# Spreading the gate projection over the second compression, two early turns, one-pass output turns and one load on another queue, in an eight-core decoder block

## The chip, the cores and the metric

The kernel runs on the eight cores of one Trainium2 chip, four on each of its two dies. Every core computes its own 128 rows of the output and nothing is exchanged. The time is the device time of the slowest core in microseconds (us). An engine is written as in the profile: PE is TensorE (PEld its weight loads), ACT is ScalarE, DVE is VectorE, POOL is GpSimd, SP is the queue that issues most transfers.

## What is computed

One decoder layer over 1024 tokens of width 1024. One projection of the normed input feeds a gated short convolution and a sparse attention of three branches, whose outputs are weighed with gates; then comes an output projection, a SwiGLU network and a last norm.

```python
def reference(x, norm1_g, w_in, conv_w, ..., norm_f_g):
    u = _rmsnorm(h, norm1_g[l])
    proj = u @ w_in[l]
    cb, cc, ch, q, kc, vc, ksl, vsl, kw, vw, g = jnp.split(proj, _split_points(), axis=-1)
    conv_out = _short_conv(cb, cc, ch, conv_w[l])
    gates = jax.nn.sigmoid(g.reshape(B, S, N_KV_HEADS, GQA, N_BRANCH))
    nsa_out = _nsa(qh, kvs(kc), kvs(vc), kvs(ksl), kvs(vsl), kvs(kw), kvs(vw), gates, ...)
    mixed = jnp.concatenate([_rmsnorm(conv_out, ...), _rmsnorm(nsa_out, ...)], axis=-1)
    h = h + mixed @ w_out[l]
    u2 = _rmsnorm(h, norm2_g[l])
    h = h + (jax.nn.silu(u2 @ w_gate[l]) * (u2 @ w_up[l])) @ w_down[l]
```

In `_nsa` the compressed branch takes blocks of 32 keys and values through a small network (`gelu(blk @ w1) @ w2`), once for the keys and once for the values. Each of the three branches is a masked softmax of scores times values; the result is the sum of the branches' outputs, each times its gate. There are 8 heads of 64 in 2 groups of 4.

## The kernel before

Each engine has a program written out by hand; semaphores tie them together, and every engine runs its own program strictly in its order. float32 products are made of three fast ones: a tile is split into `hi` (rounded, made on ACT or DVE) and `lo` (the remainder, made on POOL or DVE), and `mm3` (L950 to L954) issues hi*hi, hi*lo and lo*hi. `dense(stage, ...)` (from L1034) runs such a product over the pieces of a weight that come through a ring of buffers, and its argument `between` names work that is put ahead of a piece. The weights are raw pieces of 512 KB, loaded by SP in one fixed order as their buffers come free, and a buffer is free once the piece's `lo` is made.

The stages on PE, in order: keys and values of the first 384 tokens (`xA`, `ws`, L957 on) and of the other 640; the query projection `q`; `compress(0)` for the keys (16 float32 products of 256 columns in pairs of passes, L1079), turns of values and queries, `compress(1)` for the values; `hidden_turn(0)` (L1087); the gate projection `dense("g")`, 8 steps of 3 products with 24 columns; `second_product(0)` (L1098), which gives the compressed keys; `scores_selected(0)` (L1133). Then `dense("cc")`, `dense("ch")` and `dense("cb")`, the three convolution projections, with the scores of the four heads of each group put between their pieces, and in `ch` also `halo_sum(0)` (L1175), which adds two rows for the convolution's halo and waits for a copy by ACT.

DVE reads the scores (L1551: scale, mask, minimum) and ACT makes the exponentials (L815). The next scores reuse the same PSUM banks, so PE, DVE and ACT hand these back and forth. On ACT `compressed_hi(0)`, which waits for `second_product(0)`, stands ahead of `hidden(1)` (the gelu of the second compression, whose other half is `gelu(1)` on DVE, L1521 to L1529), and on DVE `gelu(1)` stands ahead of `masked_selected(0)`. The second set of scores, `scores_others(0)`, comes ahead of the second piece of `cc` and waits for `sel_read`, DVE's two reads of the first.

The values stage is a loop over 28 tiles (`kt`, 14 for each group of heads): `turn_probs(kt)` (4 transposes, L1201) puts probabilities in PSUM; ACT copies them to `pthi` (L851) and DVE makes `ptlo` (L1627); `values(kt)`, three tiles behind, multiplies both with the values (L1216, L1217). `values` keeps hi and lo of a value side by side, so its result has 128 rows per head: the product with the hi part and the product with the lo part, which are to be added. At a branch's end (six of them) ACT copies the sum to `osb` (L844), `folded` (L1225) multiplies it with `fold`, two stacked 64x64 unit matrices, which turns and adds it in one go, and DVE weighs it (`weighed`, L1640) and sums the branches (L1646, L1650). `weigh()` (L1573 to L1577) makes the weights from gates and row sums. After the loop come the output projection (`o00`, `o01`, `o10`, `o11`) and the network, whose weights are most of the bytes.

```python
            for kt in range(N_KT):
                probs_lo(kt)
                if kt == 1:
                    weigh()
```

## Time and profile before

| | before |
|---|---|
| median of 2 timed runs | 295.33 us (293.69 and 296.96) |
| the profiled execution | 293.18 us |
| its slowest core's span (core 4) | 291.2 us |
| spans of cores 0 to 7 | 290.6, 291.1, 289.4, 288.5, 291.2, 287.8, 287.7, 289.3 us |
| PE busy | 271.3 us, 93% |
| DVE busy | 207.9 us, 71% |
| ACT busy | 181.0 us, 62% |
| POOL busy | 75.7 us, 26% |
| moved by DMA | 64.22 MB |

The span runs from the first to the last instruction of a core; the profiled execution's own time is 1.98 us longer than it. Busy shares are averages over stages with different limits, and matmuls are pipelined, so PE's busy time is more than what it needs; the starts of its instructions show its pace. "PEclk" is the granted TensorE clock, 1.00 being 2.4 GHz and 0.50 being 1.2 GHz.

### The profile page before, as it was taken

To read this page: it belongs to the slowest core of one execution; us is meant where nothing else is said; L and a number is where in the kernel's file an instruction comes from. 1 tells how busy PE (TensorE), PEld (TensorE's weight loads), DVE (VectorE), ACT (ScalarE), POOL (GpSimd) and SP (SyncE) were. 2 spreads that over 40 slices of the span, in tenths; PEclk is the share of its full clock that TensorE was granted. 3 is DMA by queue.
4 is the path that set the end of the run, shared out by engine and by line. 5 is a ranking of instruction groups with operands and counts; after the bars stand their busy time and mean duration, and the time that the engine had idled before them with its cause. 6 is when DMAs were issued, how large, how long until landed. Compare 5 with 4: busy or idle time off the path is not lost.

```text
span 291.2 us, 4102 instructions; the slowest of 8 cores (287.7 to 291.2 us)
## 1 busy us (share of the span) xinstructions
PE 271.3 (93%) x1469; PEld 225.8 (78%) x1469; DVE 207.9 (71%) x314; ACT 181.0 (62%) x289; POOL 75.7 (26%) x62
## 2 busy tenths in 40 slices
PE   2999899999999999999999899899999999999692
PEld 2899799999889665566788687678888888889571
DVE  2799994212931576572878759999999989877834
ACT  5899132152026458646866877798878788675923
POOL 2000397368106575467457000000000000000000
PEclk9999999999999799999999999999999999999979
DMA  7995204898997996536777974999999999999201
GB/s 152 306 282 169 54 2 126 172 280 240 245 287 223 248 279 119 181 87 211 225 231 192 280 261 137 261 258 250 330 318 315 321 328 328 315 323 295 121 0 72
DMA packets 23636, 64.22 MB, mean 221 GB/s; under 512 B 3521, under 2 KB 6337, under 8 KB 23616
## 3 DMA queue, kind: packets, MB, share of 16 engines
q1 hardware_dynamic: 23328, 63.70, 75.1%
q8 instruction: 11, 0.18, 0.3%
q10 hardware_dynamic: 288, 0.27, 0.3%
q14 instruction: 9, 0.07, 0.1%
HBM read 60.81 MB, written 0.52 MB: 211 GB/s over the span
## 4 chain that ended last, share of the span: by engine, by line
PE 67%; DMA 10%; DVE 10%; issue 6%; ACT 5%; SPq 1%; ACTq 0%; DVEq 0%
PE psum L952 16%; PE psum L953 15%; PE psum L954 15%; DMA raw<-w_d 7%; PE psum L1079 5%; PE psum L1133 3%; DMA raw<-w_s 3%; DVE rstd L1403 2%; PE psum L1054 2%; PE psum L1201 2%; ACT probs L815 2%; PE psum L1216 2%; PE psum L1217 1%; PE psum L1225 1%; DVE ptlo L1627 1%
## 5 line engine op out<-in xcount | busy, mean ns | idle before, releaser
L694 ACT ACTIVATE rhi<-raw 128x1024 fp32r<-128x1024 f32 (+1 forms) x83 | 85.6, 1051 | 35.1 <-PE psum L954 17.1
L1377 DVE TENSOR_TENSOR rlo<-raw,rhi 128x1024 fp32r<-128x1024 f32 x70 | 82.5, 1219 | 7.5 <-ACT rhi L694 5.9
L595 POOL TENSOR_TENSOR rlo<-raw,rhi 128x1024 fp32r<-128x1024 f32 (+1 forms) x21 | 48.7, 2333 | 41.1 <-ACT rhi L694 27.7
L952 PE MATMUL psum<-rhi,vhi 128*128 128x512 f32 (+1 forms) x96 | 36.4, 380 | 1.3 <-issue 1.3
L954 PE MATMUL psum<-rhi,vlo 128*128 128x512 f32 (+1 forms) x96 | 35.7, 372 | 0.0
L953 PE MATMUL psum<-rlo,vhi 128*128 128x512 f32 (+1 forms) x96 | 35.7, 372 | 0.0
L1627 DVE TENSOR_TENSOR ptlo<-psum,pthi 128x512 fp32r<-128x512 f32 (+1 forms) x28 | 18.7, 686 | 9.8 <-ACT pthi L851 9.6
L952 PEld LDWEIGHTS psum<-rhi,vhi 128*128 128x128 f32 x96 | 18.1, 188 | 5.1 <-ACT vhi L895 2.1
L815 ACT ACTIVATE probs<-probs,nmax 128x1024 f32<-128x1024 f32 (+2 forms) x24 | 18.4, 768 | 5.7 <-DVE nmax L1551 5.7
L851 ACT ACTIVATE pthi<-psum 128x512 fp32r<-128x512 f32 (+1 forms) x28 | 16.3, 604 | 8.7 <-PE psum L1201 8.6
L952 PE MATMUL psum<-xBhi,wshi 128*128 128x320 f32 x64 | 20.3, 317 | 0.9 <-DVE xBlo L1397 0.9
L954 PEld LDWEIGHTS psum<-rhi,vlo 128*128 128x128 f32 x96 | 18.1, 188 | 3.3
L952 PE MATMUL psum<-rhi,hhi 128*128 128x512 f32 x44 | 18.0, 408 | 2.8 <-issue 2.8
L953 PEld LDWEIGHTS psum<-rlo,vhi 128*128 128x128 f32 x96 | 18.1, 189 | 2.9
L954 PE MATMUL psum<-xBhi,wslo 128*128 128x320 f32 x64 | 19.8, 309 | 0.0
L953 PE MATMUL psum<-xBlo,wshi 128*128 128x320 f32 x64 | 19.8, 309 | 0.0
L1424 DVE TENSOR_TENSOR tmp<-psum,rstd 128x640 f32<-128x640 f32 (+1 forms) x10 | 6.8, 707 | 15.7 <-PE psum L954 15.7
L953 PE MATMUL psum<-rlo,hhi 128*128 128x512 f32 x44 | 17.9, 406 | 0.0
L954 PE MATMUL psum<-rhi,hlo 128*128 128x512 f32 x44 | 17.7, 402 | 0.0
L1201 PE MATMUL psum<-ident,probs 128*128 128x128 f32 (+1 forms) x112 | 16.4, 273 | 0.0
L1201 PEld LDWEIGHTS psum<-ident,probs 128*128 128x128 f32 (+1 forms) x112 | 13.4, 141 | 2.9 <-DVE ptlo L1627 0.4
L952 PE MATMUL psum<-rhi,xohi 128*128 128x512 f32 (+1 forms) x40 | 15.6, 391 | 0.0
(240 smaller groups left out, 598.9 us busy)
## 6 DMA issues: line engine op xcount, KB each, us to landing
raw<-w_gate SPq DMA_DIRECT2D x22, 512.0 KB, 13.0
raw<-w_up SPq DMA_DIRECT2D x22, 512.0 KB, 12.3
raw<-w_d SPq DMA_DIRECT2D x22, 512.0 KB, 19.2
raw<-w SPq DMA_DIRECT2D x8, 512.0 KB, 6.4
raw<-w_o SPq DMA_DIRECT2D x8, 512.0 KB, 6.3
raw<-x_b SPq DMA_DIRECT2D x8, 320.0 KB, 6.9
raw<-w_s SPq DMA_DIRECT2D x8, 256.0 KB, 6.1
raw<-w_q SPq DMA_DIRECT2D x4, 512.0 KB, 8.1
```

The lines of the kernel that those rows point to most:

```text
L595: pool.tensor_tensor(dst, raw_of(p, n), as_f32(hi), ALU.subtract).then_inc(lo_pool, 1)
L694: act.activation(dst, raw_of(p, n), ACT.Copy).then_inc(w_hi, 1)
L815: ins = act.activation(probs[n][:, c0:c0 + cn], probs[n][:, c0:c0 + cn], ACT.Exp, scale=-1.0, bias=nmax[:, n, br:br + 1], accum_out=rsum[: ...
L851: act.activation(pthi[kt % NPT][0:rows, :], psum[0:rows, turn_bank(kt), :], ACT.Copy).then_inc(pt_hi, 1)
L952: pe.matmul(out, s_hi, m_hi_, start=start, stop=False)
L953: pe.matmul(out, s_hi, m_lo_, start=False, stop=False)
L954: return pe.matmul(out, s_lo, m_hi_, start=False, stop=stop)
L1079: ins = pe.matmul(psum[0:NB, 4 + n, 0:CMP_HID], blk[n][:, lp, :], raw[RAW_SLOT[p]][:, CMP_HID * q:CMP_HID * (q + 1)], start=lp == 0, stop= ...
L1133: ins = pe.matmul(psum[:, 2 * g + b, 0:cn], q_[rows, j, :], key[rows, part, c0:c0 + cn], start=q_ is qhi and part == 0, stop=q_ is qlo)
L1201: ins = pe.transpose(psum[0:rows, turn_bank(kt), P * j:P * (j + 1)], probs[n][:, col:col + rows], ident[:, :])
L1377: dve.tensor_tensor(dst, raw_of(p, n), as_f32(hi), ALU.subtract).then_inc(lo_dve, 1)
L1627: dve.tensor_tensor(ptlo[kt % NPT][0:rows, :], psum[0:rows, turn_bank(kt), :], as_f32(pthi[kt % NPT][0:rows, :]), ALU.subtract).then_inc(p ...
```

## The change

Five edits stand in the diff. (1) The gate projection is no longer a run of its own: its 8 steps of 3 small products stand behind the last 8 of the 16 products of `compress(1)`, and `second_product(0)` moves behind `scores_selected(0)`. (2) In `ch`, `halo_sum(0)` moves from ahead of the first piece to ahead of the second, behind `scores_others(2)`. (3) The turns of tiles 0 and 1 move ahead of the last piece of `cb`, and `weigh()` on DVE from tile 1 to tile 4. (4) `folded` turns `osb` with the unit matrix (`pe.transpose`, 128 columns) in place of the product with `fold`; hi and lo halves stay apart in `parts`, DVE weighs and sums them with four instructions for each branch, and one add at a group's end joins them. `fold` and its making on POOL are gone. (5) The first load of `ws` is issued from ACT's queue, ahead of `g1`, and ACT splits it ahead of its wait for `g1`.

```diff
             for p in RAWS[:EARLY]:
-                load(p)
+                if p != ("ws", 0):
+                    load(p)
...
+            act.dma_start(raw_of(("ws", 0), 4 * P), a["w_s"][0]).then_inc(raw_in[RAW_SLOT[("ws", 0)]], 16)
             act.dma_start(g1[:, :], a["g1"]).then_inc(g1_in, 16)
...
             act.activation(inv_f[:, :], eps[:, :], ACT.Sqrt)
+            hi(("ws", 0))
             act.wait_ge(g1_in, 16)
...
+            def gate_step(k):
+
+                c = slice(NGATE * k, NGATE * (k + 1))
+                ins = mm3(psum[:, 6, 0:NGATE], own_hi(k), own_lo(k), rhi[ring_slot(g_piece)][:, c],
+                          rlo[ring_slot(g_piece)][:, c], k == 0, k == KD - 1)
+                if k == KD - 1:
+                    ins.then_inc(w_used, 1)
...
-                    ins.then_inc(w1_used, 1)
+                        if n == 1 and lp == LP // 2 - 1:
+
+                            pe.wait_ge(vt_hi, len(V_UNITS))
+                            pe.wait_ge(vt_lo, len(V_UNITS))
+                            wait_lo(pe, ("r", g_piece))
+                        if q == 3:
+                            ins.then_inc(w1_used, 1)
+                        if n == 1 and LP // 2 <= lp < LP // 2 + KD:
+                            gate_step(lp - LP // 2)
...
-            pe.wait_ge(vt_hi, len(V_UNITS))
-            pe.wait_ge(vt_lo, len(V_UNITS))
-            dense("g", psum[:, 6, :], own_hi, own_lo)
-            second_product(0)
-
...
             scores_selected(0)
+            second_product(0)
             pe.wait_ge(g_exp, 1)
...
-            def after_selected():
-                scores_selected(2)
+            def after_others():
+                scores_others(2)
                 halo_sum(0)
...
-                  between=[(0, after_selected), (1, lambda: scores_others(2)),
+                  between=[(0, lambda: scores_selected(2)), (1, after_others),
...
+            def first_turns():
+                turn_probs(0)
+                turn_probs(1)
+
+            pe.wait_ge(halo_ok, 1)
+            dense("cb", psum[:, 7, :], own_hi, own_lo, between=[(1, lambda: halo_sum(1)), (3, first_turns)])
...
-                    ins = pe.matmul(psum[:, OUT_BANK[g], HD * j:HD * (j + 1)], osb[:, g % 2, P * j:P * (j + 1)],
-                                    fold[:, :], start=True, stop=True)
+                    ins = pe.transpose(psum[:, OUT_BANK[g], P * j:P * (j + 1)], osb[:, g % 2, P * j:P * (j + 1)],
+                                       ident[:, :])
...
+                for j in range(GQA):
+                    n = GQA * u_ + j
+                    acc, o_, w = parts[:, u_, j, :], psum[:, OUT_BANK[gr], P * j:P * (j + 1)], wgt[:, n, col:col + 1]
+                    if br == 0:
+                        ins = dve.tensor_scalar(acc, o_, w, None, ALU.mult)
+                    else:
+                        ins = dve.scalar_tensor_tensor(acc, o_, w, acc, ALU.mult, ALU.add)
+                ins.then_inc(o_part, 1)
                 if br == 2:
...
-                if kt == 1:
+                if kt == 4:
                     weigh()
```

How PE's program moves around the gates. Before, from the end of `compress(1)` (its products read `blk_v`) to the scores; rows of the gates' eight equal steps stand once:

```order
L1079 MATMUL psum<-raw_149,blk_v 126x256 x4
L1087 MATMUL psum<-ident,hid 128x126 x2
L952 MATMUL psum<-rhi_121,xohi 128x24
L953 MATMUL psum<-rlo_125,xohi 128x24
L954 MATMUL psum<-rhi_121,xolo 128x24
L1098 MATMUL psum<-hidT,w2k 128x63 x4
L1133 MATMUL psum<-ksel,qhi 128x512 x4
L1133 MATMUL psum<-ksel,qlo 128x512 x2
```

Of the change, the same place; of the eight steps the last stands:

```order
L1084 MATMUL psum<-raw_148,blk_v 126x256
L947 MATMUL psum<-rhi_120,xohi 128x24
L948 MATMUL psum<-rlo_124,xohi 128x24
L949 MATMUL psum<-rhi_120,xolo 128x24
L1100 MATMUL psum<-ident,hid 128x126 x2
L1141 MATMUL psum<-ksel,qhi 128x512 x4
L1141 MATMUL psum<-ksel,qlo 128x512 x2
L1111 MATMUL psum<-hidT,w2k 128x63 x4
```

The products with 24 columns now follow one product of the compression each, and the second product of the keys (`hidT`, `w2k`) stands behind all the scores of `ksel` (12 products before it where there were none).

How DVE's program moves in the middle of the values loop, where two branches of the first head group end. Before:

```order
L1627 TENSOR_TENSOR ptlo_108<-psum,pthi_104 128x512
L1640 TENSOR_TENSOR parts<-psum,wgt 128x256
L1646 TENSOR_TENSOR nsa<-parts 128x256
L1627 TENSOR_TENSOR ptlo_109<-psum,pthi_105 128x512
L1640 TENSOR_TENSOR parts<-psum,wgt 128x256
L1650 TENSOR_TENSOR nsa<-nsa,parts 128x256
L1627 TENSOR_TENSOR ptlo_110<-psum,pthi_106 128x512
```

And of the change:

```order
L1641 TENSOR_TENSOR ptlo_107<-psum,pthi_103 128x512
L1661 SCALAR_TENSOR_TENSOR parts<-psum,wgt,parts 128x128 x4
L1641 TENSOR_TENSOR ptlo_108<-psum,pthi_104 128x512
L1661 SCALAR_TENSOR_TENSOR parts<-psum,wgt,parts 128x128 x4
L1665 TENSOR_TENSOR nsa<-parts 128x256
L1641 TENSOR_TENSOR ptlo_109<-psum,pthi_105 128x512
```

Two instructions of 256 columns at each branch's end became four of 128, and one of the two instructions that read and write SBUF alone (`nsa`) is gone.

## Rows read from the trace of the kernel before

**Rows 1.** Engine windows, core 4: PE, PEld, DVE, ACT, POOL busy, PEclk, DMA share, GB/s
```profile
170.00:180.00 10.00, 10.00 (x51) 7.60 (x50) 6.12 (x12) 7.30 (x12) 0.00 (x0) 1.00 0.50 164
210.00:220.00 10.00, 10.00 (x46) 8.29 (x45) 9.96 (x10) 7.62 (x9) 0.00 (x0) 1.00 1.00 320
```

**Rows 2.** The chain that ended last, core 4, from 182 us: start, us, what
```profile
250.78 21.27 DMA raw<-w_d
```

**Rows 3.** Timeline, core 4, around 175 us: start, us, engine, line, operation
```profile
175.32 2.35 DVE L1377 TENSOR_TENSOR rlo<-raw,rhi 128x1024 fp32r<-128x1024 f32 x2
...
181.29 4.90 SPq L501 DMA_DIRECT2D raw<-w_d  x3
```

**Rows 4.** Timeline, core 4, the start; in brackets the idle time before
```profile
1.18 0.42 SPq L501 DMA_DIRECT2D raw<-w_s  x1
...
12.62 0.56 DVE L1403 TENSOR_TENSOR rstd<-rstd,sq 128x384 f32<-128x384 f32 x1 [0.37 <-ACT sq L724]
```

**Rows 5.** Timeline, core 4, the gate projection and what follows
```profile
92.47 0.26 PE L952 MATMUL psum<-rhi,xohi 128*128 128x24 f32 x1
...
95.15 1.46 PE L1098 MATMUL psum<-hidT,w2k 128*128 128x63 f32 x8
...
101.92 0.56 PE L1133 MATMUL psum<-kwc,qhi 64*128 64x320 f32 x4
```

**Rows 6.** Timeline, core 4, one step of the values loop on PE
```profile
146.35 0.48 PE L1216 MATMUL psum<-pthi,vsel 128*128 128x512 f32 x1
...
146.91 0.60 PE L1201 MATMUL psum<-ident,probs 128*128 128x128 f32 x4
147.26 0.47 PE L1216 MATMUL psum<-pthi,vsel 128*128 128x512 f32 x1
```

**Rows 7.** Timeline, core 3, the same place as rows 5
```profile
95.28 1.08 PE L1098 MATMUL psum<-hidT,w2k 128*128 128x63 f32 x8
96.29 0.73 PE L1133 MATMUL psum<-ksel,qhi 64*128 64x512 f32 x4
...
97.55 0.40 PE L1133 MATMUL psum<-ksel,qlo 64*128 64x512 f32 x2
...
101.49 0.56 PE L1133 MATMUL psum<-kwc,qhi 64*128 64x320 f32 x4 [1.03 <-DVE nmax L1551]
```

**Rows 8.** PE windows of 2 us, core 4: PE busy, PEclk, DMA share, GB/s
```profile
96.00:98.00 2.00, 2.00 (x11) 0.50 1.05 172
...
272.00:274.00 2.00, 0.31 (x3) 1.00 0.25 102
...
276.00:278.00 2.00, 2.00 (x8) 0.65 0.02 8
278.00:280.00 2.00, 2.00 (x6) 0.50 0.00 0
```

**Rows 9.** Timeline, core 4, the first halo sum
```profile
116.56 1.02 PE L1175 MATMUL psum<-halo_in,fold 4*2 4x512 f32 x2 [0.71 <-ACT halo_in L831]
...
117.50 0.50 PE L952 MATMUL psum<-rhi,xohi 128*128 128x512 f32 x1
```

**Rows 10.** Timeline, core 4, the loop's first tiles
```profile
138.09 1.91 PE L1201 MATMUL psum<-ident,probs 128*128 128x128 f32 x16
...
142.73 0.50 PE L1216 MATMUL psum<-pthi,vsel 128*128 128x512 f32 x1 [0.49 <-DVE ptlo L1627]
```

**Rows 11.** Timeline, core 4, a branch's end on PE
```profile
149.60 1.00 PE L1225 MATMUL psum<-fold,osb 128*128 128x64 f32 x8
...
150.44 0.60 PE L1201 MATMUL psum<-ident,probs 128*63 128x128 f32 x4
```

**Rows 12.** Timeline, core 4, DVE in the loop
```profile
156.34 0.42 DVE L1640 TENSOR_TENSOR parts<-psum,wgt 128x256 f32<-128x256 f32 x1
...
156.79 1.75 DVE L1646 TENSOR_TENSOR nsa<-parts 128x256 f32<-128x256 f32 x1
...
165.99 1.64 DVE L1656 SCALAR_TENSOR_TENSOR mlo<-psum,gmix,mhi 128x128 fp32r<-128x128 f32 x6 [0.34 <-ACT mhi L860]
```

More of the change, by code:

```diff
@@ L241, in hymba_block @@
         ident = small("ident", [P, P])
-        fold = small("fold", [P, HD])
         fold2 = small("fold2", [P, HALO])
@@ L607, in _ @@
             pool.memset(ident[:, :], 0.0).then_inc(own_pool, 1)
-            pool.memset(fold[:, :], 0.0).then_inc(own_pool, 1)
-            pool.wait_ge(own_pool, 2)
+            pool.wait_ge(own_pool, 1)
             pool.affine_select(out=ident[:, :], in_=ident[:, :], compare_op=ALU.not_equal, fill=1.0, base=0,
                                pattern=[[-1, P]], channel_multiplier=1).then_inc(consts, 1)
-            pool.affine_select(out=fold[:, :], in_=fold[:, :], compare_op=ALU.not_equal, fill=1.0, base=0,
-                               pattern=[[-1, HD]], channel_multiplier=1).then_inc(own_pool, 1)
-            pool.wait_ge(own_pool, 3)
-            pool.affine_select(out=fold[:, :], in_=fold[:, :], compare_op=ALU.not_equal, fill=1.0, base=-HD,
-                               pattern=[[-1, HD]], channel_multiplier=1).then_inc(consts, 1)
             for d in range(2):
@@ L663, in _ @@
             pool.tensor_tensor(u2[:, :], u2[:, :], taps[0][:, :], ALU.mult).then_inc(own_pool, 1)
+            pool.wait_ge(own_pool, 7)
+            pool.tensor_tensor(conv[:, :], conv[:, :], u1[:, :], ALU.add).then_inc(own_pool, 1)
             pool.wait_ge(own_pool, 9)
-            pool.tensor_tensor(conv[:, :], conv[:, :], u1[:, :], ALU.add).then_inc(own_pool, 1)
-            pool.wait_ge(own_pool, 11)
             pool.tensor_tensor(conv[:, :], conv[:, :], u2[:, :], ALU.add).then_inc(conv_sum, 1)
@@ L715, in x_split @@
                 act.activation(dst, raw_of(p, tn), ACT.Copy, scale=g1[:, k:k + 1]).then_inc(x_hi, 1)
-                if part == "A":
+                if part == "A" and k:
                     hi(("ws", k))
@@ L1069, in _ @@
             dense("q", psum[:, 0, :], own_hi, own_lo)
+            g_piece = pieces_of("g")[0]
+            def gate_step(k):
[4 more added lines that the diff above has]
+                    ins.then_inc(w_used, 1)
             def compress(n):
@@ L1153, in _ @@
             pe.wait_ge(k_lo, len(K_UNITS))
-            pe.wait_ge(consts, 5)
+            pe.wait_ge(consts, 4)
             scores_selected(0)
+            second_product(0)
             pe.wait_ge(g_exp, 1)
@@ L1176, in halo_sum @@
                           stop=True).then_inc(halo_mm, 1)
-            def after_selected():
-                scores_selected(2)
+            def after_others():
+                scores_others(2)
                 halo_sum(0)
             dense("ch", psum[:, 5, :], own_hi, own_lo, psum[0:2 * HALO, 4, :],
-                  between=[(0, after_selected), (1, lambda: scores_others(2)),
+                  between=[(0, lambda: scores_selected(2)), (1, after_others),
                            (2, lambda: scores_selected(3)), (3, lambda: scores_others(3))])
-            pe.wait_ge(halo_ok, 1)
-            dense("cb", psum[:, 7, :], own_hi, own_lo, between=[(1, lambda: halo_sum(1))])
             def turn_probs(kt):
@@ L1237, in _ @@
             for kt in range(N_KT):
-                turn_probs(kt)
+                if kt >= 2:
+                    turn_probs(kt)
                 if kt >= LAG:
@@ L1639, in weighed @@
                     dve.wait_ge(wgt_ok, 1)
-                dve.tensor_tensor(parts[:, u_, br, :].rearrange("p (h d) -> p h d", d=HD),
-                                  psum[:, OUT_BANK[gr], 0:GQA * HD].rearrange("p (h d) -> p h d", d=HD), w,
-                                  ALU.mult).then_inc(o_part, 1)
-                o = nsa[:, GQA * HD * u_:GQA * HD * (u_ + 1)]
-                if br == 1:
-                    dve.wait_ge(o_part, gr + 1)
-                    did(dve.tensor_tensor(o, parts[:, u_, 0, :], parts[:, u_, 1, :], ALU.add))
+                else:
+                    dve.wait_ge(o_part, gr)
+                col = (SEL, WIN, CMP)[br]
+                for j in range(GQA):
[3 more added lines that the diff above has]
+                        ins = dve.tensor_scalar(acc, o_, w, None, ALU.mult)
+                    else:
+                        ins = dve.scalar_tensor_tensor(acc, o_, w, acc, ALU.mult, ALU.add)
+                ins.then_inc(o_part, 1)
                 if br == 2:
                     dve.wait_ge(o_part, gr + 1)
-                    settle()
-                    dve.tensor_tensor(o, o, parts[:, u_, 2, :], ALU.add).then_inc(o_done, 1)
+                    dve.tensor_tensor(nsa[:, GQA * HD * u_:GQA * HD * (u_ + 1)].rearrange("p (h d) -> p h d", d=HD),
+                                      parts[:, u_, :, 0:HD], parts[:, u_, :, HD:2 * HD], ALU.add).then_inc(o_done, 1)
             def mixed_lo(n):
```

8 lines of the change are left out of this document (3 added, 5 removed).

## The prediction

> **What bounds the kernel now.** The share of busy time by engine puts PE first (93%), so I read where PE stops and what restarts it: first the engine windows, then SP's queue, the chain, and the timelines of the four places that the change touches. The last hundred microseconds are full twice over. From about 181 us PE issues one product after the other and the transfers run at 320 GB/s with a DMA share of 1.00 [rows 1]; the chain names one transfer of the last weights for 21 us [rows 2]. Nothing in the change touches that stretch. What it can do is begin earlier: between 170 and 180 us the DMA share is only 0.50 [rows 1], because SP waits until DVE has made the next remainders, at 175.32 us, before it may load again; the loads that fill the rest of the run start at 181.29 us [rows 3]. So whatever PE and DVE gain or lose before 181 us moves the end by about as much, and DVE's place at 175 to 183 us counts as much as PE's. I make the sum for core 4, the slowest of the profiled execution, at four places.
>
> **The start (the first load of `ws` on ACT's queue).** SP issues the first `ws` at 1.18 us, behind another load, and an issue takes 0.42 [rows 4]. Now `ws` goes at once on ACT's queue and every later load of SP one place, 0.42 us, earlier; `g1` goes one issue later, and ACT does the two splits in the other order, so PE's first product needs both of them done and starts no earlier. DVE is the bound of this stage once it has its data: after the last wait for a load, 0.37 us ahead of 12.62 us [rows 4], it has no gap. The gain lies between nothing (the transfers limited by bandwidth, not by issue) and 0.42; I take 0.3, near the 0.37 that DVE waits. On ACT's queue the table load stands behind the added issue and has more than a microsecond to spare.
>
> **The gates.** In a run of their own the 24 small products take from 92.47 to 95.15 us, 0.112 us each [rows 5]. 24 columns need a tenth of that; the price is the weight load, which a narrow product can't cover. What a narrow product costs among wide ones is in the values loop: a step of 0.91 us holds two wide products and four turns [rows 6]; less two times 0.23, the four cost 0.45, again 0.11 each. Only one load hides behind a wide product, and the wide product that follows has its own load uncovered. A step of the new order is one product of `compress(1)` (two passes, which hide one load) and three gate products: 3 x 0.112 are added, 8 times, 2.7 us. So spreading moves the cost into the compression and saves none of it. Its bounds are 0 and 2.7 saved; I take 0.
>
> The Trainium skill, "TensorE: Matmul & The Clock Gate", section on the weight load, says that PE pulls weight loads ahead of products in flight, so that the next tile's weights load while this one's product runs. If that reached several loads deep the three gate loads would vanish behind the compression's passes and 2.7 us with them; by the row above the sum has 0.
>
> What does change is the order behind. `second_product(0)` now comes after the 12 score products of `scores_selected(0)`, which take from 96.29 to 97.55 us and two products of 0.23 more, 1.5 us at full clock [rows 7]. PE's own total stays. But ACT runs `hidden(1)` only behind `compressed_hi(0)`, and DVE runs `masked_selected(0)` only behind `gelu(1)`, so the chain second product, copy, gelu, reading of scores, `scores_others(0)` starts 1.5 us later. Before, on a core at full clock it already ends last: on core 3 PE waits 1.03 us for DVE's reading before 101.49 us [rows 7]. So there the step costs 1.5 us, and PE waits some 2.6 us. On core 4 part of this was paid in another coin: behind the run of narrow products its granted clock was 0.50 (1.2 GHz) at 96 to 98 us [rows 8], so the product and scores took longer, and `scores_others(0)` started 6.77 us behind the second product's start (95.15 to 101.92 [rows 5]) where core 3 needs 6.21 (95.28 to 101.49 [rows 7]): 0.56 more. With the wide passes between the gates I expect no fall there: 1.5 less 0.56 is a **loss of 1.0 us**. Behind it PE and DVE alternate without slack, so nothing gives it back. SP's loads of `ch` wait for the end of `compress(1)` and go 2.7 us later; they are used 10 us after, so this hides.
>
> **The halo sum.** PE waits 0.71 us for ACT's copy, the halo sum starts at 116.56, and the first piece of `ch` at 117.50 [rows 9]. Moved behind `scores_others(2)`, its 0.94 us are still paid, and the wait, 0.71 to 0.9 with the engine's hand-over, goes, since ACT's copy is then 3 us old. I take **0.85 saved**.
>
> **The early turns.** The loop begins with PE waiting for the first `ptlo`: above all 0.49 us ahead of 142.73 [rows 10], because `weigh()` holds DVE there. From the first turn at 138.09 to there [rows 10] are 4.64 us; PE issues 24 transposes at 0.112 and 4 wide products at 0.23 in them, 3.6 us, so 1.0 is waiting. With tiles 0 and 1 turned ahead of the last piece of `cb` their remainders are made behind its products. The turns themselves still cost their 0.9. At tile 4 `weigh()` stands against a lead of three tiles, 2.7 us, of which copy and remainder take about half, and it just fits: 0.9 saved, bounds 0.4 and 1.0.
>
> **The output turns.** The fold of a branch takes 0.84 us, 149.60 to 150.44 [rows 11]; four turns take 0.45 [rows 6], so six branches give PE 2.3 us. The bill goes to DVE. One weighing of 256 columns is 0.42 to 0.45; four of 128 I price by six of that shape with PSUM input in 1.64 us [rows 12], 0.27 each, 1.1 us for a branch (bounds 0.8 and 1.4). For a head group: before 3 x 0.42 and 2 x 0.43, 2.1; now 3.3 and one add, 3.7. In the first group DVE gains one thing: its add of two SBUF tiles took 1.75 us instead of 0.43 [rows 12], while POOL was at work on remainders, and only one such add is left.
>
> The Trainium skill, "SBUF — State Buffer", section on the shared port pair, says that a DVE instruction with two SBUF inputs blocks fully while a GpSimd instruction that reads SBUF holds the pair. The 1.75 us row agrees.
>
> So through the first group PE's gains (0.9 and three times 0.39) arrive nearly whole at the convolution's product on DVE, 1.3 us. Behind that ACT is last (copy, square root, six scaled copies), which shifts but doesn't shrink. Then the added 0.65 us of the branch that ends at tile 26 stands right ahead of the last `ptlo`, which the output projection waits for: 0.6 of the 1.3 is left. The last two branches are folded within `o00`; PE saves 0.8 there, but DVE has 4 x 0.27 twice and one add to do before it makes the next remainders (the 175.32 us row), against 1.8 us before, and it comes out 0.1 ahead. **Loop and early turns together: 0.7 saved**, of 3.2 that PE alone would have; bounds -0.6 and 2.0.
>
> **Sum.** -0.3 +1.0 -0.85 -0.7 = -0.85 us on the profiled 293.18: 292.3. The two timed runs before, 293.69 and 296.96, lie above it; adding the 0.5 us to the nearer one gives **292.8 us** as the time to expect, 2.5 below the median of 295.33.
>
> **Rivals.**
> *The weight loads hide.* If the gates cost nothing inside the compression, the whole chain starts 2.7 us earlier: 290.1. For it: one load does hide behind each wide product. Against it: rows 6. Chance 0.10.
> *DVE doesn't eat the turns' gain.* If four small weighings cost no more than 0.8 us for a branch and the tail at 175 us has room, the loop gives 2.0 instead of 0.7: 291.5. Against it: DVE is 9.96 of 10 us busy behind [rows 1]. Chance 0.17.
> *Slower.* The new wait of about 2.6 us ahead of `scores_others(0)` lets the clock fall. On core 4 PE was busy 0.31 of 2 us at 272 to 274, and at 276 to 280 the clock was 0.65 and 0.50 [rows 8]; that costs 0.7 and 1.0, 1.7 us together. The slowest of eight cores decides, so one core is enough. With the first loss at its full 1.5 and the loop's gain at its lower bound (DVE behind in the loop) this gives 292.8 + 0.5 + 1.7 + 1.3 = 296.3. It decides from a wait of some 2.5 us on. Against it: the fall behind the run of narrow products goes. Chance 0.20.
> *The forecast*: 0.53.
>
> **Numbers.** The range goes to the slower rival's 296.3 and, below, to 289.8, which takes in the hidden loads with a little more from the loop. A measurement of this kernel can tell about 2% (5.9 us) from no change. None of the cases reaches that alone; below 289.4 I give 0.05, above 301.2 0.02, within 0.93.
>
> **What the profile would show.** In `compress(1)` a step with gate products of 0.77 us against 0.43 without (0.43 in both: the first rival). A PE wait for DVE's `nmax` of 2 to 3 us ahead of the first `kwc` scores, and the granted clock behind it. No wait ahead of the halo sum. Tile 0's values without a wait. Turns of `osb` in 0.45 us, DVE's four weighings in 1.1 us, one `nsa` add for a head group. I would be wrong if the wait ahead of `scores_others(0)` were below 1.5 us, if DVE's weighings were much off 0.27, or if the last transfers didn't start earlier when DVE's remainders at 175 us do.

## The result and the profile after

| | before | after |
|---|---|---|
| median of the timed runs | 293.78 us (42 runs) | 295.70 us (43 runs) |
| ratio after to before, 95% interval | | 1.0063, 1.0043 to 1.0082 |
| the profiled execution | 293.18 us | 294.35 us |
| its slowest core's span | 291.2 us (core 4) | 292.5 us (cores 0 and 5) |

The changed kernel is 0.63% slower, about 1.9 us. That is inside the forecast range and inside 2%, but the forecast was a gain of 0.85 us: the sign was wrong. (The 295.33 us shown ahead of the prediction was the median of two runs only.)

The page of the kernel after, of its slowest core, core 5: span, busy times, clock by fortieths, and the chain of waits.

```profile
span 292.5 us, 4069 instructions; the slowest of 8 cores (287.8 to 292.5 us)
...
PE 268.1 (92%) x1445; PEld 222.8 (76%) x1445; DVE 210.4 (72%) x330; ACT 181.1 (62%) x289; POOL 75.3 (26%) x59
...
PEclk9999999999999979999999999999999999999979
...
PE 72%; DVE 9%; DMA 9%; ACT 5%; issue 4%; ACTq 0%; DVEq 0%
```

PE's busy time fell from 271.3 to 268.1 us and DVE's rose from 207.9 to 210.4, as the diff makes it, and yet the end is later. Two fortieths show a lower clock: the last but one, as before, and the fifteenth, at 102 to 110 us (before it was the fourteenth, behind the narrow products of the gates). So the whole question is where PE stood. I cut the run at PE instructions that both kernels have and took the mean over eight cores of each stretch (differences of starts in PE's timelines):

| stretch on PE, us | before | after |
|---|---|---|
| start of `compress(1)` | 85.80 | 86.20 |
| from there to the first `kwc` scores | 16.48 | 17.67 |
| to the first values (`pthi`, `vsel`) | 38.26 | 38.95 |
| to the convolution's turn | 21.52 | 20.16 |
| to the output projection | 10.01 | 10.51 |
| to the turn of `h` | 12.53 | 12.49 |
| the network's first turn of `glu` stands at | 205.12 | 206.50 |
| from there to the start of PE's last instruction | 78.08 | 77.58 |

The loop's first part won 1.36 us, and the part up to the output projection gave 0.50 back. The start lost 0.40, the order behind the gates 1.19, and the stretch with the halo sum, which had to gain about 1.2 (0.85 for the halo sum and 0.4 ahead of the first values), lost 0.69. The last stretch, in which nothing was changed, is no constant: it ranges from 76.8 to 80.9 us over the cores of before and from 76.2 to 80.0 over those of the change, and in both profiles the slowest cores are those in which it is longest.

**The start.** Timeline of the kernel after, core 5; ACTq is ACT issuing a transfer, `g<-g` is the load of `g1`.

```profile
1.18 0.45 ACTq L739 DMA_DIRECT2D g<-g  x1
...
4.86 0.63 ACT L687 ACTIVATE wshi<-raw 128x512 fp32r<-128x512 f32 x1 [1.71 <-DMA raw<-w_s]
...
6.70 0.61 ACT L708 ACTIVATE xAhi<-raw,g 128x384 fp32r<-128x384 f32 x1 [1.21 <-DMA g<-g]
7.37 1.65 PE L967 MATMUL psum<-xAhi,wshi 128*128 128x384 f32 x4 [7.37 <-ACT xAhi L708]
```

The first product waits for `g1`, 4 KB, which now lands 5.5 us after its issue (4.6 to 6.3 over the cores). In the mean of the cores PE starts at 7.38 us, before at 5.34.

**The gates and the order behind them.** Timeline of the kernel after, core 5, PE: the last step of the compression with gates, and what follows; compare [rows 5, 7].

```profile
94.67 0.68 PE L1084 MATMUL psum<-raw,blk_v 128*126 128x256 f32 x2
94.99 0.36 PE L947 MATMUL psum<-rhi,xohi 128*128 128x24 f32 x1
...
95.43 0.43 PE L1100 MATMUL psum<-ident,hid 126*128 126x126 f32 x2
95.80 0.73 PE L1141 MATMUL psum<-ksel,qhi 64*128 64x512 f32 x4
...
97.39 1.10 PE L1111 MATMUL psum<-hidT,w2k 128*128 128x63 f32 x8
...
103.62 0.90 PE L1141 MATMUL psum<-kwc,qhi 64*128 64x320 f32 x4 [2.75 <-DVE nmax L1565]
104.29 0.50 PE L1141 MATMUL psum<-kwc,qlo 64*128 64x320 f32 x2
```

A step takes 0.76 us (94.67 to 95.43). The wait for DVE's reading is 2.75 us, and the scores behind it are slow: four products of 320 columns take 0.67 us (103.62 to 104.29). The windows say why. PE windows of 2 us, core 5: PE busy, PEclk, DMA share, GB/s; [rows 8] were such windows of before.

```profile
100.00:102.00 2.00, 0.86 (x4) 1.00 0.98 242
102.00:104.00 2.00, 0.38 (x2) 0.85 0.92 293
104.00:106.00 2.00, 2.00 (x13) 0.50 1.01 274
106.00:108.00 2.00, 2.00 (x8) 0.79 0.99 340
108.00:110.00 2.00, 2.00 (x16) 1.00 0.99 283
```

The clock falls to 0.50 (1.2 GHz) behind the wait. It does so in all eight cores; in cores 6 and 7 for some 2 us longer. Within the spread gates it falls nowhere, where before it fell behind the run of narrow products in five cores (core 4 of them in [rows 8]).

**The halo sum.** Core 5, PE: no wait ahead of it where [rows 9] had 0.71 us.

```profile
122.61 1.02 PE L1184 MATMUL psum<-halo_in,fold 4*2 4x512 f32 x2
123.56 0.51 PE L947 MATMUL psum<-rhi,xohi 128*128 128x512 f32 x1
```

**The loop.** Core 5, PE: the early turns, the first values, a folded branch, and further on two waits.

```profile
141.37 1.03 PE L1207 MATMUL psum<-ident,probs 128*128 128x128 f32 x8
142.16 0.48 PE L1229 MATMUL psum<-pthi,vsel 128*128 128x512 f32 x1
...
150.79 0.60 PE L1238 MATMUL psum<-ident,osb 128*128 128x128 f32 x4
151.23 0.60 PE L1207 MATMUL psum<-ident,probs 128*63 128x128 f32 x4
...
162.16 0.51 PE L1229 MATMUL psum<-pthi,vsel 128*128 128x512 f32 x1 [1.00 <-DVE ptlo L1641]
...
172.68 0.50 PE L1229 MATMUL psum<-pthi,vcc 63*128 63x512 f32 x1 [0.89 <-DVE ptlo L1641]
```

The same stretch on DVE, core 5, with POOL's remainders beside it and SP's load of the last weights:

```profile
156.50 4.72 POOL L595 TENSOR_TENSOR rlo<-raw,rhi 128x1024 fp32r<-128x1024 f32 x2
...
158.68 1.11 DVE L1661 SCALAR_TENSOR_TENSOR parts<-psum,wgt,parts 128x128 f32<-128x128 f32 x4
159.83 1.68 DVE L1665 TENSOR_TENSOR nsa<-parts 128x256 f32<-128x256 f32 x1
...
170.92 1.11 DVE L1659 TENSOR_SCALAR parts<-psum,wgt 128x128 f32<-128x128 f32 x4
171.95 0.67 DVE L1641 TENSOR_TENSOR ptlo<-psum,pthi 63x512 fp32r<-63x512 f32 x1
175.48 2.36 DVE L1661 SCALAR_TENSOR_TENSOR parts<-psum,wgt,parts 128x128 f32<-128x128 f32 x8 [2.86 <-PE psum L1238]
...
178.22 2.35 DVE L1391 TENSOR_TENSOR rlo<-raw,rhi 128x1024 fp32r<-128x1024 f32 x2
...
183.50 4.90 SPq L500 DMA_DIRECT2D raw<-w_d  x3
```

Four turns of a branch take 0.44 us (150.79 to 151.23; the fold took 0.84 [rows 11]) and the first values start with no wait. But both later waits of PE are for remainders that stand behind DVE's weighings, the first of them also behind `nsa`, which takes 1.68 us here. That one instruction makes the cores differ: over the eight cores it takes 0.42 to 2.59 us, and the stretch from the first values to the convolution's turn is in each core 18.98 or 18.99 us plus its length. So DVE sets this stretch, and the one add that is left costs 0.75 us more in the mean than the 0.42 that it takes alone. The remainders of the late weights stand at 178.22 us (175.32 [rows 3]), and the loads that fill the rest of the run at 183.50 (181.29 [rows 3]).

### The profile page after: what moved, and what is told of

It is laid out like the page before. It is cut to its first block, busy times and chain, and to the rows that moved or that the text cites. A ratio compares the mean times of both kernels' runs of the same rounds, so it can differ in the third digit from the quotient of the medians.

```text
span 292.5 us, 4069 instructions; the slowest of 8 cores (287.8 to 292.5 us)
## 1 busy us (share of the span) xinstructions
PE 268.1 (92%) x1445; PEld 222.8 (76%) x1445; DVE 210.4 (72%) x330; ACT 181.1 (62%) x289; POOL 75.3 (26%) x59
## 4 chain that ended last, share of the span: by engine, by line
PE 72%; DVE 9%; DMA 9%; ACT 5%; issue 4%; ACTq 0%; DVEq 0%
PE psum L947 17%; PE psum L948 16%; PE psum L949 16%; DMA raw<-w_d 7%; PE psum L1084 5%; PE psum L1141 4%; PE psum L1207 3%; PE psum L1049 2%; DMA g<-g 2%; DVE rlo L1391 2%; DVE parts L1661 2%; PE psum L1229 2%; PE psum L967 1%; PE psum L1230 1%; DVE ptlo L1641 1%
## 5 line engine op out<-in xcount | busy, mean ns | idle before, releaser
L947 PE MATMUL psum<-rhi,xohi 128*128 128x512 f32 (+1 forms) x40 | 16.8, 421 | 0.0
```

The source lines that it names most:

```text
L947: pe.matmul(out, s_hi, m_hi_, start=start, stop=False)
```

## The experiments

Each ratio is to the kernel before, run on the same chip; four kernels went together each time: the runs named x_ on one chip, those named z_ on a second, y_gates and those named w_ on a third. The change itself was not among them; its 1.0063 is from the runs of the result. The stretches are the table's, as means over the cores of one profiled execution. The last of them must be compared with care: from the first turn of `glu` on, the means are 76.3 to 76.8 us on the first two chips and 77.6 to 78.6 on the third.

**x_order: the old order alone**

```diff
-            scores_selected(0)
             second_product(0)
+            scores_selected(0)
```

> The change with one edit undone: the keys' second product stands ahead of the first scores again; the gates stay spread over the compression. Theory (the order makes the loss: the second product comes 1.5 us later, PE then waits 2.75 us for DVE ahead of the first kwc scores, and behind that wait all eight cores run at half clock for 3 to 5 us): the product waits about 0.5 us for ACT's copy of the turned hidden tile, the first kwc scores start 16.5 us behind the start of the second compression instead of 17.67, no core's clock falls behind them, and the loop over tiles starts 2.7 us earlier; total 2.7 us less than the change. Rival (DVE's four weighings per branch make the loss): nothing is gained in total, since the loop's end is bound by DVE.

Measured: 0.9953 (0.9921 to 0.9985), 289.86 us against 291.59. Two lines, and the kernel is faster than before; against the 1.0063 of the change that is 1.1%, some 3.2 us, where 2.7 was expected. Core 5, PE:

```profile
97.65 1.08 PE L1111 MATMUL psum<-hidT,w2k 128*128 128x63 f32 x8 [0.67 <-ACT hidT L782]
...
103.85 0.56 PE L1141 MATMUL psum<-kwc,qhi 64*128 64x320 f32 x4 [1.01 <-DVE nmax L1565]
```

The wait is 1.01 us, and the clock stays at 1.00 in all eight cores. From `compress(1)` to the `kwc` scores it takes 16.79 us in place of 17.67, and from there to the values 37.11 in place of 38.95. So the order itself is worth 0.88, and what followed from it 1.8, 2.7 us in the stages.

**x_filler: the wait kept, but PE kept at work in it**

```diff
+            def with_filler():
+                pe.wait_ge(cc_lo, 1)
+                for _ in range(24):
+                    pe.matmul(psum[:, 4, 256:512], qhi[:, 0, :], ksel[:, 0, 0:256], start=True, stop=True)
+                scores_others(0)
...
-                  between=[(1, lambda: scores_others(0)), ...
+                  between=[(1, with_filler), ...
```

> The change with 24 products of 256 columns into an unused part of PSUM put into PE's wait ahead of the first kwc scores; their result is read by nobody. Theory (half of the loss at this place is the clock that falls behind the wait): the kwc scores start as late as in the change, 17.7 us behind the start of the second compression, but no core's clock falls, and the tiles' loop starts 1.6 us earlier than in the change; total 1.6 us less. Rival (the clock has no part): nothing changes, or it is slower by what the added products take.

Measured: 1.0005 (0.9983 to 1.0026). The `kwc` scores start no earlier (17.70 us behind `compress(1)`), but the stretch behind them falls from 38.95 to 37.12. Core 5, timeline and one window:

```profile
101.50 3.02 PE L1174 MATMUL psum<-ksel,qhi 128*128 128x256 f32 x24
104.45 0.56 PE L1141 MATMUL psum<-kwc,qhi 64*128 64x320 f32 x4
```

```profile
104.00:106.00 2.00, 2.00 (x19) 1.00 0.84 215
```

Twenty-four useless products buy 0.58% (1.0063 to 1.0005, about 1.7 us). The start of the scores is the same and the clock is 1.00 in all eight cores, so the 1.83 us in the stretch are the price of the fallen clock and of nothing else. That settles the cause of the larger part. (The 0.58% compares ratios of two chips; the intervals don't overlap.)

**x_start: the load of `ws` back on SP's queue**

```diff
-                if p != ("ws", 0):
-                    load(p)
+                load(p)
...
-            act.dma_start(raw_of(("ws", 0), 4 * P), a["w_s"][0])...
```

> The change with one edit undone: the first load of ws is issued by SP again and split behind g1. Theory (g1, now second on ACT's queue, lands 5.5 us behind its issue instead of 3.0, so the first product starts at 7.4 us instead of 5.3): the first product is back at 5.3 us, but DVE takes most of the difference up, so the second compression starts 0.4 us earlier; total 0.4 us less than the change. Rival (the start is worth its whole 2 us): 2 us less.

Measured: 1.0021 (0.9992 to 1.0051); the first product at 5.37 us, `compress(1)` at 85.80 instead of 86.20. More came back than the 0.40 that was expected: 0.42%, 1.2 us. In this profile the clock fell behind the 2.75 us wait in five cores, not eight, which shortens that stretch to 38.08; that the start's edit did that isn't shown. Core 0, one of the three without a fall:

```profile
102.00:104.00 2.00, 0.00 (x0) 1.00 1.11 315
104.00:106.00 2.00, 1.41 (x13) 1.00 0.91 244
```

PE did nothing from 102 to 104 us, and the clock stayed at 1.00. So the same wait lets the clock fall in most cores and not in each.

**x_both: both undone**

> The change with both undone, so that the spread gates, the moved halo sum, the early turns and the output turns are left. Theory: 3.1 us less than the change, so about 1.2 us faster than the kernel before. Rival (the output turns lose on DVE what PE gains): not faster than the kernel before.

Measured: 0.9926 (0.9899 to 0.9953). Within the intervals the two effects add, and what is left of the change is a gain of 2.2 us, 1 us more than expected.

**z_g1first: x_order, with `g1` issued ahead of `ws` on ACT's queue**

```diff
-            act.dma_start(raw_of(("ws", 0), 4 * P), a["w_s"][0])...
             act.dma_start(g1[:, :], a["g1"]).then_inc(g1_in, 16)
+            act.dma_start(raw_of(("ws", 0), 4 * P), a["w_s"][0])...
```

> x_order (the kernel with the order behind the gates restored) with g1 issued ahead of the first w_s on ACT's queue instead of behind it. Theory A (g1, 4 KB in small pieces, lands late because the packets of w_s stand ahead of it on the same queue): g1 lands 3 us after its issue as in before, the first product starts at 5.4 to 5.9 us instead of 7.5, and the ratio is that of x_both, 0.992 to 0.994. Rival B (any two loads on ACT's queue at that time are slow together, or w_s lands late in turn): the first product at 7 us or later, ratio 0.995 or more.

Measured: 0.9944 (0.9918 to 0.9971), the first product at 7.16 us, where x_order has 7.48: no difference in the time. Neither expectation fits whole. The view of DMA issues (KB, us to landing) for core 5 and the first 10 us, of the change and then of z_g1first:

```profile
raw<-w_s ACTq DMA_DIRECT2D x1, 256.0 KB, 4.1
g<-g ACTq DMA_DIRECT2D x1, 4.0 KB, 5.5
```

```profile
raw<-w_s ACTq DMA_DIRECT2D x1, 256.0 KB, 3.8
g<-g ACTq DMA_DIRECT2D x1, 4.0 KB, 2.7
```

`g1` lands late because of its place (5.5 us second, 2.7 first, 2.9 alone on that queue before). But `ws` in second place lands late in turn (ACT's split of it starts at 4.96 us on core 0 and at 6.48 on core 4) and holds the first product in `g1`'s stead. Behind 4 KB on ACT's queue it lands 3.8 to 6.2 us after its issue over the cores; before, issued at the same time on SP's queue behind the 192 KB of an `x_a`, it took 2.9 to 3.8. What stands ahead of it doesn't explain that. SP's further loads, which are now issued 0.5 us earlier beside it, may; no run tested it, and the cause stays open. The Trainium skill, "DMA: Bandwidth & Descriptors", section on queues, rings and completion order, says that each DMA engine consumes the descriptors of one issuer's queue in ring order; the 5.5 us behind 256 KB agree.

**y_gates: before, with the gates spread and nothing else**

```diff
             hidden_turn(0)
-            dense("g", psum[:, 6, :], own_hi, own_lo)
             second_product(0)
...
+                        if n == 1 and LP // 2 <= lp < LP // 2 + KD:
+                            gate_step(lp - LP // 2)
```

> The kernel before with the gates' steps spread over compress(1) and nothing else: the second product stays ahead of the scores. Theory from the profiles: spreading costs and saves PE nothing (the stretch from compress(1) to the second product's neighbours stays at 9.7 to 9.9 us), takes away the fall of the clock behind the run of narrow products (1.2 GHz for some 2 us in 5 of 8 cores of the kernel before), and uncovers the wait for hidT (0.67 us in x_both) that the gates used to cover. So the kwc scores start 16.8 us behind compress(1) in all cores (before: 15.93 to 17.94, mean 16.48), and the ratio is 0.999 to 1.002. Rival (the narrow products' weight loads hide between wide ones): 14.5 us or less, ratio 0.993 or below.

Measured: 1.0024 (0.9980 to 1.0067), no difference. Seven cores take 16.62 to 16.83 us to the `kwc` scores, and the clock is 1.00 in all eight from 94 to 106 us, so the burst was what lowered it before. Of the kernel before, the three cores whose clock stayed at 1.00 take 15.94 us: at full clock spreading costs 0.7 us here, the wait for `hidT`, and the clock that no longer falls pays for it in the mean. One core takes 17.78 us with its clock at 1.00. DVE, core 3:

```profile
97.52 1.58 DVE L1536 TENSOR_TENSOR hid<-hid 126x256 f32<-126x256 f32 x1
...
99.46 0.43 DVE L1540 TENSOR_TENSOR hid<-hid 126x256 f32<-126x256 f32 x1
```

The same kind of instruction takes 1.58 and 0.43 us. The first shows what `nsa` shows at 159.83 us above: two inputs in SBUF, beside POOL at work. It ends at 99.10 us, 0.28 behind the end of POOL's remainder (98.82), and `nsa` at 161.51, 0.29 behind POOL's at 161.22; so does the 1.75 us row of [rows 12] (158.54 and 158.26). Each took as long as POOL's instruction still ran.

**z_nofold: x_both with the output turns undone, on PE and on DVE**

```diff
-                    ins = pe.transpose(psum[:, OUT_BANK[g], P * j:P * (j + 1)], osb[:, g % 2, P * j:P * (j + 1)],
-                                       ident[:, :])
+                    ins = pe.matmul(psum[:, OUT_BANK[g], HD * j:HD * (j + 1)], osb[:, g % 2, P * j:P * (j + 1)],
+                                    fold[:, :], start=True, stop=True)
```

> x_both with the output turns undone (product with fold, DVE's weighing in one instruction of 256 columns, its add in SBUF for each branch). By my prediction's working DVE eats most of what PE gains: PE loses 2.3 us here, DVE gets back 3.2, and the time is 0.3 us above x_both, ratio 0.993 to 0.995; in the stages, the values loop up to the turn of the convolution is 1.2 us longer and the stretch from there to the output projection 0.5 to 0.6 shorter. Rival (PE sets the loop, DVE's extra work is hidden): 2 us or more above x_both, ratio 0.999 or above, and no shorter stretch behind the convolution's turn.

Measured: 0.9958 (0.9929 to 0.9987), above x_both's 0.9926, with intervals that overlap. The stretch to the convolution's turn grows by 0.6 us (19.96 to 20.56; 1.2 was expected). The next one falls from 10.51 to about 9.5 in six cores and rises to 11.37 in two, where the clock fell. Core 2, one wait and two windows:

```profile
166.05 1.45 PE L1243 MATMUL psum<-fold,osb 128*128 128x64 f32 x8 [1.05 <-ACT osb L844]
```

```profile
164.00:166.00 2.00, 0.74 (x2) 1.00 0.94 272
...
168.00:170.00 2.00, 2.00 (x7) 0.50 0.96 344
```

At full clock the output turns are a small loss, 0.4 us (DVE's 1.0 against PE's 0.6). In the time they are a gain or nothing. One reason can be the clock: with the old form it fell in this stretch in 5 of 24 cores (two here, two of before, one of y_gates), while the new form takes 10.5 us in all 64 cores of the eight runs that have it unchanged. That this makes the time is not shown, as the mean turn of `glu` stands at 202.68 us here and at 202.89 in x_both. DVE does eat PE's gain. All eight cores have the wait of 1.05 to 1.08 us; the two whose clock fell have another of 0.41 to 0.42 us shortly ahead of it, but x_both has the same pair and takes 10.51 us in every core. Why these two fell stays open.

**z_noearly: x_both with the early turns and `weigh()` as before**

```diff
-                if kt >= 2:
-                    turn_probs(kt)
+                turn_probs(kt)
...
-                if kt == 4:
+                if kt == 1:
                     weigh()
```

> x_both with the early turns undone and DVE's weigh() back at tile 1. By the prediction's working the loop's first tiles wait 0.9 us for their remainders: ratio 0.995 to 0.996, 0.9 us above x_both, with a wait for ptlo ahead of the first tiles' values. Rival (the turns only move, and the wait goes to a later tile): no more than 0.3 us above x_both, ratio 0.992 to 0.9935.

Measured: 0.9960 (0.9935 to 0.9985). The values start 0.40 us later and the stretch behind them is 0.27 longer (20.23 against 19.96): 0.7 us in all, of the 0.9 expected.

**z_best: x_both, and the keys' chain inside the compression**

```diff
                             gate_step(lp - LP // 2)
+                        if n == 1 and lp == 11:
+                            hidden_turn(0)
+                        if n == 1 and lp == 14:
+                            second_product(0)
...
             compress(1)
-            hidden_turn(0)
-            second_product(0)
             scores_selected(0)
```

> x_both, and inside the second compression the turn of the first hidden tile stands behind step 11 and the keys' second product behind step 14, so both lie beside work and neither waits. In x_both PE waits 0.67 us for hidT and 1.03 us for DVE's reading ahead of the first kwc scores. If the chain second product, copy, gelu, reading of scores is what ends last there, it starts 1.3 us earlier: the kwc scores stand some 15.3 to 15.7 us behind the start of compress(1) in place of 16.79, no clock falls, and the ratio to the kernel before is about 0.988 (1.3 us below x_both). Rival (the gates and scores themselves, not the chain, set the place; or the narrow products closer together let the clock fall): 16.4 or more, ratio 0.992 or above.

Measured: 0.9908 (0.9873 to 0.9943), 288.51 us against 291.13. Faster than before by 0.9% (1.2% was expected), and than the change by 1.5% (both against before). The scores start 16.02 us behind `compress(1)`, 0.77 earlier and not 1.3: ACT's exponential of the gates stands ahead of the copy of the compressed keys, and waits for the last gate step.

**w_a, w_ac, w_acd: three more steps on DVE, each on top of the last**

```diff
-OUT_BANK = [6, 1, 0, 6, 1, 6]
+OUT_BANK = [6, 1, 0, 6, 1, 0]
...
-                for g in groups_ending(kt - LAG - 2):
-                    weighed(g)
+                if kt == N_KT - 2:
+                    return
+                for q in ((kt - 1, kt) if kt == N_KT - 1 else (kt,)):
+                    for g in groups_ending(q - LAG - 2):
+                        weighed(g)
```

```diff
+                if n == 0:
+                    gelu_end(0)
+
+            def gelu_end(n):
+                hd = hid[0:NB]
                 dve.wait_ge(tanh_out, n + 1)
...
             masked_selected(0)
+            gelu_end(1)
```

```diff
+            w_lo(("r", LATE))
+            Made.r = LATE + 1
             for kt in range(N_KT - LAG - 2, N_KT):
                 for g in groups_ending(kt):
                     weighed(g)
```

> z_best, and DVE makes the last tile's remainder ahead of the fourth branch's four weighings instead of behind them (the last branch takes PSUM bank 0, so that its products don't wait for these weighings). In z_best PE waits 0.89 us for that remainder, behind 1.12 us of weighing. If the weighings there are what the output-turn edit costs, the last values start 0.9 us earlier, the stretch from the convolution's turn to the output projection is 9.6 us instead of 10.51 in all cores, DVE's tail (the weighings of the last two branches, the remainders of the output weights) starts as much earlier, and the ratio to the kernel before falls by 0.003 to 0.988. Rival (DVE only shifts its work, another wait takes the place): 10.2 us or more, ratio 0.990 to 0.991.

> w_a, and DVE reads the first selected scores ahead of the last instruction of gelu(1). In z_best PE waits 1.18 us ahead of the first kwc scores for this reading, 0.85 us of which DVE spends on the hyperbolic tangent's return and gelu's end. If that chain on DVE sets the place, the kwc scores start 0.85 us earlier (15.2 us behind the start of compress(1) instead of 16.02), nothing behind them is later, and the ratio falls by another 0.003 to 0.985. Rival (gelu's end comes late in turn and the second hidden turn waits): the stretch from kwc scores to the first values grows from 37.1 us by as much, and the time is that of w_a.

> w_ac, and DVE makes the first remainder of the late output weights ahead of the last two branches' weighings, in a gap of 2.8 us in which it waits for PE's turns. If DVE's unbroken work from these weighings to the h sums is what sets the h turn (12.49 us behind the output projection's start in every core of every kernel so far), the h turn comes 0.5 to 1.0 us earlier: 11.5 to 12.0 us, ratio down by another 0.002 to 0.003. Rival (ACT has that weight's high part too late, so DVE waits there and the weighings slip): 12.5 us or more.

Measured: 0.9909 (0.9874 to 0.9943), 0.9894 (0.9839 to 0.9949) and 0.9887 (0.9843 to 0.9930); none can be told from z_best's 0.9908, and the expected 0.988, 0.985 and a further step of 0.002 to 0.003 were not reached. In the stages each did something. w_a: 9.55 us from the convolution's turn to the output projection, from 10.51, in all cores, so the last remainder behind DVE's weighing did cost 0.95. w_ac: the `kwc` scores at 15.11, 0.91 earlier in most cores, but the stretch behind them is 37.74 in place of 37.1, as the rival said. w_acd: the turn of `h` 0.27 earlier, since DVE waits 1.45 us for ACT's high part. Where these gains went is in part open. w_a's mean `glu` turn stands at 201.83 us (z_best 201.78), w_ac's at 201.42 and w_acd's at 201.40; from there to the end they take 77.58, 78.62 and 78.22 us, and y_gates, on the same chip, 77.95. One execution spreads over its cores from 76.2 to 82.4 us there, so a gain of 0.4 us can't be followed to the end. Core 6 of w_ac, the slowest, shows what makes the spread: the chain that ended last, and PE windows.

```profile
244.07 23.98 DMA raw<-w_d
268.07 1.07 ACT rhi L686
269.16 2.44 DVE rlo L1393 x2
```

```profile
270.00:272.00 2.00, 0.20 (x2) 1.00 0.25 100
272.00:274.00 2.00, 0.47 (x1) 0.56 0.13 51
274.00:276.00 2.00, 2.00 (x6) 0.50 0.04 14
```

Weights that land at 268.05 us pass through ACT and DVE, and `hlo`, which PE needs, stands on DVE behind them. PE waits 3.34 us for it, and then runs at 1.2 GHz. Without a wait this stretch takes 76.2 us, as in six cores of z_nofold.

## Why the prediction was wrong

The measured terms at the network's first turn of `glu` are +0.40 (start), +1.19 (order), +1.83 (clock, in the mean of the cores), -0.74 (halo sum) and -1.31 (loop and early turns), together +1.4 us (205.12 to 206.50); the forecast had -0.3, +1.0, nothing, -0.85 and -0.7.

**The gates: right.** "Spreading moves the cost into the compression and saves none of it", 0.77 us a step: measured 0.76. The first rival (290.1 us), which read the Trainium skill's rule ("TensorE: Matmul & The Clock Gate", section on the weight load) as several loads deep, fell: three narrow loads don't hide here.

**The wait: right, and then misjudged.** I forecast a PE wait of some 2.6 us and it is 2.75; a loss of 1.0 us and it is 1.19. What I did not see is that the old run of gates had covered ACT's copy of `hidT`: with the product first again PE waits 0.67 for it (x_order). So the new order costs only 0.88 of that; the rest goes with spreading.

**The clock: the step that failed.** The sum has no term for the clock behind the new wait. "With the wide passes between the gates I expect no fall there" was true of the gates, and I let it stand for the whole place. The fall went, and another came 7 us later, behind the very wait that I had just put in the sum. I had the mechanism as the slower rival, at 0.20, from a row with PE busy 0.31 of 2 us [rows 8]; the new window of core 5 holds 0.38, and all eight cores fell. That it "decides from a wait of some 2.5 us on" had no row of its own and is no sharp line: behind 2.75 us 8 of 8 cores fell here and 5 of 8 in x_start, behind 2.16 us the one core of y_gates did not, and behind 1.05 to 1.08 us two of eight did in z_nofold. I priced it at 1.7 us; it measured 1.5 in six cores and about 2.9 in cores 6 and 7 (the stretch against x_filler's 37.12), and 0.58% of the time. Put into the sum, -0.85 + 1.7 is +0.85 us: the sign of the result. That the measured 295.70 lies so near the rival's 296.3 is in part luck: the 1.3 us for the loop at its lower bound, which it holds, did not come, and the 0.7 at the start, which it lacks, did. The Trainium skill, "TensorE: Matmul & The Clock Gate", section on the oscillation of the clock, describes waits between bursts of products, each of which is paid for by a slow start of the next burst. The traces of the change and of x_filler agree for this wait of 2.75 us, those of three cores of x_start don't.

**The start: the second miss.** I took "`g1` goes one issue later" for the cost of one issue, 0.42 us, and put nothing into the sum for it. From issue to landing it took 5.5 us behind `ws`, 2.7 ahead of it, and -0.3 became +0.4. Nor is the 0.37 us on which I leaned a wait for a load: by its row [rows 4] DVE waits there for ACT's square.

**The halo sum: right.** 38.26 less 37.12 (x_filler) is 1.14, less 0.40 for the early turns: 0.74 saved, 0.85 forecast.

**The early turns: a little less.** 0.7 of the forecast 0.9.

**The output turns: right in kind.** 1.11 us for four weighings (1.1 forecast), two adds fewer in all, DVE takes back what PE gains, -0.4 instead of about -0.2 at full clock. The whole loop with early turns: the table's stretches give 21.52 + 10.01 + 12.53 less 20.16 + 10.51 + 12.49, 0.9, and 0.4 ahead of it, 1.3 us where I had 0.7; the bounds reached to 2.0. Of that, 0.4 is clock: in cores 0 and 1 of before it fell ahead of the output projection (11.10 and 11.40 us there, 9.60 in the mean of the other six). The working did not hold in its parts: 0.9 and three times 0.39 are 2.1, not the 1.3 that I called "nearly whole", and up to the convolution's turn 1.8 us were won (21.52 less 20.16, and 0.4 ahead of it), while behind it 0.9 was lost at full clock (10.51 against 9.60) where I had 0.7. That the sum came out near is in part these two cancelling. That one slow `nsa` stays was foreseen from the 1.75 of [rows 12], but the sum priced it at 0.43; it took 1.18 in the mean of the cores. It is on the chain: behind it PE waits 1.00 us at 162.16. The Trainium skill, "SBUF — State Buffer", section on who interferes with whom, calls the port pair that DVE shares with GpSimd an exclusive lock; this row and the 1.58 us in y_gates, both of which end 0.3 us behind POOL's instruction, agree.

**The end: half right.** In the mean of the cores SP's last loads went from 182.28 to 183.66 us, 1.4 later like the turn of `glu`. Over the runs the time follows that turn: in x_both it comes 2.2 us earlier than before and the time is 2.2 less, in z_best 3.3 and 2.7, in w_acd 3.7 and 3.3. So the place before 181 us does decide. But "full twice over" is wrong of the last hundred microseconds: on core 4 of before PE waits 2.78 us ahead of 275.1, and that wait, not an early loss, makes it the slowest core (its turn of `glu`, at 204.14, is among the earliest). A sum for one core can't tell which core will end last.

## What to carry to other kernels

When an edit adds a wait of PE to a place where PE was steadily busy, put the slower clock behind that wait into the sum itself, not among the rivals; a few products that nobody needs are a cheap test. When work is taken out from between two dependent steps, ask what latency it covered. And a small transfer that gates the first product keeps its queue to itself: with either order of the two loads on ACT's queue the first product started at 7.2 to 7.5 us, and at 5.4 with `g1` alone there.

## What I had not expected of the hardware

A PE wait of 2.75 us lowered the clock in eight cores of eight and, in x_start, in five of eight; one of 1.0 us in none (x_order), and in z_nofold waits of 1.05 to 1.08 us in eight cores went with a fall in two. Twenty-four products of 256 columns in the wait, on data at hand, kept it at 1.00. A 4 KB load took 5.5 us to land behind one of 256 KB and 2.7 ahead of it, and the 256 KB took 3.8 to 6.2 us behind the 4 KB (z_g1first). One DVE product of SBUF tiles of 126x256 took 0.43 us, 0.93 (w_a) or 1.58 (y_gates), in the same place of the program in different cores, and so moved a whole core by up to 1.2 us. Wherever it was slow, it ended 0.28 or 0.29 us behind the end of POOL's instruction.
